# Recurrence to merge as one stage, a shared adaLN head, and table sets placed by hand, in a two-layer hybrid trunk on one core

## The chip, the core and the metric

One NeuronCore of a Trainium2 chip. Its engines run on their own queues and meet at semaphores: TensorE (PE in the profile; PEld is its weight load), VectorE (DVE), ScalarE (ACT), GpSimd (POOL) and SyncE (SP), which here only issues DMAs. The metric is the device time of one execution in microseconds. The kernel before takes 2727.4 us, the median of three runs (2726.47 to 2729.49).

## The reference

Two layers over 640 tokens of 1024 channels: 512 latent tokens and 128 context tokens, all in float32. Cut to what matters for the change:

```
for each layer:
  mod   = silu(cond) @ w_ada + b_ada               # adaLN: 6 x 1024 values, for c and c_ctx
  h     = rmsnorm(x) * (1 + sc1) + sh1
  parts = h @ w_in    # hq hi hff hfb hog | naq nak nav | mu mv | sq sk sv | gates
  A = rmsnorm_heads(hgrn(hq, hi, hff, hfb)) * g * silu(hog)   # chunked recurrence, both directions
  B = neighbourhood attention(naq, nak, nav) + context keys
  C = mu * (ws @ rmsnorm_groups(mv) + b)                      # mixer, in chunks of 128 tokens
  D = windowed attention(rope(sq), rope(sk), sv) + sink + context keys
  x = x + g1 * (sum_n sigmoid(gates_n) * (branch_n @ w_branch_n)) @ w_out
  x = x + g2 * hierarchical_moe(rmsnorm(x) * (1 + sc2) + sh2)
y = rmsnorm(x) * final_g
```

The keys and values of the context (nk, nv, sk, sv) and the recurrence's states are outputs too.

## The kernel before

**Layout.** Activations lie feature-major, 128 channels by 640 tokens: `x`, `h`, and `fm` with thirteen such tiles (hq, hog, naq, nak, mu, sq in pairs, sk). Token-major ones (hi, nav, mv, sv, the gates of the recurrence) lie in `tmr`. Weights stream through `ring`, four slots of 1 MB; SP loads pair p when pair p - 4 has been read (`layer`, L550), in an order fixed by `make_plan` at build time, and waits in that order.

**Jobs.** Most of PE's work is a list of jobs (`run_job`), job n in the PSUM slot n % 2 (banks 0-1 or 2-3). PE fills the slot, ACT or DVE empties it, and PE waits for the slot's last job but one. A layer is: `stats` (sums of squares by a matmul with ones, L621), `hgrn_in`, `hgrn`, `hgrn_out`, `mix_in`, `attention`, `merge`, `out`, `stats` again, router and sort, seven passes of a loop over the experts' blocks and an eighth, `back`. A matmul of float32 stands as two instructions in the trace.

**Recurrence.** `hgrn` runs ten units (five token tiles, two directions). In each unit's gaps PE does a `run_filler`: the projections nak, naq, sq, mu, in bank 6 (L647, L652).

**Between recurrence and merge.** `hgrn_out`: ACT squares branch A (L1139), PE sums over heads (L629), ACT takes logarithm and exponential (L1143, L1145), DVE scales (L1556). `mix_in`: nav, mv (token-major, L691), sk (L629), sv (L691), three rotations (`rope`: one matmul L702 and three DVE passes L1288 to L1291 each), and the mixer (`mlp`: L708, L1298, L1300) behind mv's norm (L1564, L1566, L1569). Then ACT issues four stores of the context's keys and values (L1196 to L1199).

**Attention.** Twenty tiles: neighbourhood (na) and window (swa), two head pairs each, four latent token tiles and a context tile (CT). A tile passes through: scores on PE into banks 0-3 (`s`, L920, L924); DVE adds bias or mask and copies them to one of three buffers, which frees the banks (L1591, L1592), and takes the row maximum (L1600); ACT's exponential with row sums (L1157); DVE's reciprocal (L1606); POOL scales (L1826); PE transposes into banks 4-6 (`t`, L936); ACT copies them out (L1166); PE multiplies with the values into bank 7 (`pv`, L952); DVE copies the output (L1611). The engines run it as a pipeline with the order written out: in `step` PE does s(step + 3), pv(step - 1), t(step); DVE the scores of tile step + 3 (which wait for t(step), the buffer's last reader), the reciprocal of step + 2 and the output of step - 1; ACT the exponential of step + 2 and the copy of step.

**Merge.** Per 128 output channels four gates and four projections; beside them DVE forms the next adaLN values as weighted sums over the ring's pairs (L1403, L1405), which PE closes with eight small matmul instructions a pair (L791). The first eight pairs of layer 0 have no merge ahead of them: `first_modulations` makes them on PE, sixteen products of two columns for each pair (L803), before anything else.

**Table sets.** ACT's functions live in sets; a load (ACT_TABLE_LOAD) stands before a function of another set, placed automatically.

Of the kernel before, what the change touches and what calls it, by code (L numbers as in the profile page):

```python
# [57 lines left out]
HEAD_PAIRS = 8  # L58
ADA_OPS = 12
# [23 lines left out]
class Filler:  # L83


    def __init__(self, kind, products):
        self.kind, self.products = kind, products


def make_plan():  # L90
# [30 lines left out]
    parts["hgrn_out"] = [Job("onorm", a) for a in range(2)]  # L121
    mix = tm("nav") + tm("mv")
    u = take(("in", COL["sk"]), ("in", COL["sv"]))
    mix += [Job("fm", ("sk", SK, 0), [u[0]]), Job("tm", ("sv", 0, LT, P), [u[1]]), Job("tm", ("sv", LT, TILES, P), [u[1]])]
    mix += [Job("rope", t) for t in (SK, SQ, SQ + 1)] + [Job("mlp", a) for a in range(2)]
    parts["mix_in"] = mix
# [46 lines left out]
    return units[:before], group_units, parts, start, read_by, sums, fillers, filled_by  # L173


UNITS0, UNITS_G, PARTS, START, READ_BY, ADA_PAIR, FILLERS, FILLED_BY = make_plan()
# [11 lines left out]
def filled(name, dst):  # L188

    return 1 + [n for n, f in enumerate(FILLERS) if f.kind == "lat" and f.products[0][:2] == (name, dst)][0]  # L190
# [101 lines left out]
OWN_STEPS = {"act": (7, 0), "dve": (609 - 8, 0)}  # L292


def build(nc, A):
    ctx = ExitStack()
    with ctx:
# [72 lines left out]
        osq = view(scr, 0, 2, T)  # L370
        ors = view(scr, 1280, 2, T)
        sbs = [view(scr, 2 * T * n, 2, T) for n in range(3)]
        pts = [view(scr, 6 * T, 2 * T), o[:, :, :].rearrange("p a t -> p (a t)")]
        mvsq = view(scr, 3203, TILES, BW)
# [72 lines left out]
        sums_ready = counted("sums_ready", N_ADA)  # L447
        ada_full = counted("ada_full", N_ADA, HEAD_PAIRS)
# [11 lines left out]
        fill_out = counted("fill_out", NU)  # L460
        b_full = counted("b_full", NU)
# [15 lines left out]
        osq_ready = counted("osq_ready", 2)  # L477
# [51 lines left out]
        def alone(eng):  # L529

            eng.sem_inc(passed)

        def read_out(l, pair, g=None):
# [3 lines left out]
            if pair in FILLED_BY:  # L537
                return fill_full.sem, fill_full.at(l, FILLED_BY[pair])
            value = job_full.at(l, READ_BY[pair])
# [7 lines left out]
        def _(sp):  # L547
# [41 lines left out]

            for pair in range(HEAD_PAIRS):  # L590
                if pair >= RING:
                    sp.wait_ge(ada_full.sem, pair - RING + 1)
                sp.dma_start(ring[:, pair % RING, :], A["ws"][DEPTH * DRAM_PAIRS + pair]).then_inc(arrived[pair % RING].sem, 16)
            for pair in range(RING):
                sp.wait_ge(ada_full.sem, HEAD_PAIRS - RING + pair + 1)
# [15 lines left out]
        def _(pe):  # L611
# [44 lines left out]

            def run_job(l, n, j, g=None):
# [35 lines left out]
                elif j.kind == "onorm":  # L693
                    pe.wait_ge(osq_ready.sem, osq_ready.at(l, j.arg + 1))
                    mm = product(dst, lambda k: c("block"), lambda k, a, b: osq[:, j.arg, a:b], 1)
                elif j.kind == "rope":
                    a = j.arg
                    if a == SK:
                        pe.wait_ge(*out_of(l, job_at("mix_in", "fm", ("sk", SK))))
                    else:  # L700
                        pe.wait_ge(fill_out.sem, fill_out.at(l, filled("sq", a)))
                    mm = pe.matmul(dst[:, 0:LAT], c("perm"), fm[:, a, 0:LAT], start=True, stop=True)  # L702
                elif j.kind == "mlp":
                    pe.wait_ge(v_ready.sem, v_ready.at(l, 1))
                    for gg in (2 * j.arg, 2 * j.arg + 1):
                        at = HD * (gg % 2)
                        for i in range(TILES):
                            mm = pe.matmul(dst[at:at + HD, i * P:(i + 1) * P], mv[:, i, gg * HD:(gg + 1) * HD],  # L708
                                           pa("ws", 4, P)[:, gg, :], start=True, stop=True)
# [1311 lines left out]
```

## Time and profile before

| | |
|---|---|
| median of 3 runs | 2727.4 us |
| the profiled execution | 2726.92 us, span 2725.3 us |
| PE busy | 2515.3 us (92%) |
| DVE / ACT / POOL busy | 1046.3 / 452.6 / 259.0 us |
| mean granted PE clock | 0.952 |
| ring loads | 312 of 1 MB, 5.0 us to landing (median) |

Stretches are times from the span's start. The head ends and the first projections begin at 87.3; the recurrence of layer 0 ends near 317, merge begins at 505, the expert blocks at 1012; layer 1 repeats it from 1390. A granted clock of 1.00 is 2.4 GHz, 0.50 is 1.2 GHz; a value between is the mean over the stretch.

### The profile page before, as it was taken

The page shows a single profiled execution, that of the slowest core. Times are in us where ns is not written, and L with a number is a line of the kernel's source. Part 1 is how long each engine was busy: PE and PEld are TensorE (multiplying, and loading weights), DVE is VectorE, ACT ScalarE, POOL GpSimd, SP SyncE. Part 2 cuts the span into 40 slices and gives each one's busy share as a digit, 9 for nine tenths or more (in the row PEclk, how much of TensorE's full clock was granted, in tenths as well). Part 3 has the DMA queues.
Part 4 walks back from the last instruction along what each step waited for, and adds up shares of the span by engine and source line. Part 5 has one row for each costly group of instructions (what it writes and reads, how often), then busy time and mean ns, then how long its engine had stood idle before and what let it go on. Part 6 is the DMA issues. An engine that isn't in the chain of part 4 may idle for free.

```text
span 2725.3 us, 36172 instructions
## 1 busy us (share of the span) xinstructions
PE 2515.3 (92%) x14124; PEld 1790.0 (66%) x14124; DVE 1046.3 (38%) x2165; ACT 452.6 (17%) x729; POOL 259.0 (10%) x415
## 2 busy tenths in 40 slices
PE   7999987899999979999969999679999998999994
PEld 7766665555555578888747667455555556878783
DVE  0557534455555121111135762535555522111112
ACT  0232214200000020101022222430000003110102
POOL 0035103100000010000001430310000000000000
PEclk9999987999999969999979999889999996999997
DMA  6410110133333128888831002003233321888882
GB/s 246 149 47 32 42 53 1 41 137 116 139 116 124 62 70 304 315 310 311 300 118 56 10 31 91 1 9 143 112 135 121 124 77 48 270 309 314 309 306 109
DMA packets 59172, 382.23 MB, mean 140 GB/s; under 512 B 7152, under 2 KB 9632, under 8 KB 18336
## 3 DMA queue, kind: packets, MB, share of 16 engines
q1 hardware_dynamic: 47376, 338.19, 34.6%
q0 software_dynamic: 7872, 30.48, 3.1%
q10 hardware_dynamic: 3792, 11.78, 1.1%
q8 instruction: 86, 1.41, 0.2%
q14 instruction: 46, 0.38, 0.0%
HBM read 363.10 MB, written 21.53 MB: 141 GB/s over the span
## 4 chain that ended last, share of the span: by engine, by line
PE 90%; DVE 3%; issue 3%; ACT 2%; DMA 1%; ACTq 0%; POOL 0%; DVEq 0%; POOLq 0%
PE ps L629 34%; PE ps L756 17%; PE ps L763 8%; PE ps L691 6%; PE ps L647 4%; PE ps L866 3%; PE ps L803 2%; PE ps L952 2%; PE ps L936 2%; PE ps L621 2%; PE ps L791 1%; PE ps L684 1%; PE ps L652 1%; PE ps L970 1%; PE ps L920 1%
## 5 line engine op out<-in xcount | busy, mean ns | idle before, releaser
L629 PE MATMUL ps<-h_sb,ring_sb 128*128 128x512 f32 (+1 forms) x2368 | 655.5, 435 | 0.0
L629 PEld LDWEIGHTS ps<-h_sb,ring_sb 128*128 128x128 f32 x2368 | 363.3, 191 | 283.5 <-issue 283.3
L756 PEld LDWEIGHTS ps<-scr_sb,ring_sb 128*128 128x128 f32 x4096 | 467.3, 192 | 33.3 <-issue 33.3
L756 PE MATMUL ps<-scr_sb,ring_sb 128*128 128x128 f32 x4096 | 467.9, 275 | 3.3 <-ACT scr_sb L1077 3.3
L1405 DVE SCALAR_TENSOR_TENSOR o_sb<-ring_sb,cond_sb,o_sb 128x256 f32<-128x256 f32 x672 | 296.0, 482 | 11.9
L763 PE MATMUL ps<-ring_sb,scr_sb 128*128 128x512 f32 x512 | 231.9, 595 | 1.2 <-DVE scr_sb L1319 1.2
L1331 DVE SCALAR_TENSOR_TENSOR fm_sb<-ps,cs_sb,fm_sb 128x1024 f32 (+1 forms) x48 | 61.6, 1284 | 289.2 <-PE ps L763 289.2
L691 PE MATMUL ps<-ring_sb,h_sb 128*128 128x256 f32 (+1 forms) x832 | 167.5, 364 | 4.6 <-ACT scr_sb L1145 4.6
L691 PEld LDWEIGHTS ps<-ring_sb,h_sb 128*128 128x128 f32 x832 | 147.9, 193 | 23.3 <-ACT scr_sb L1145 5.0
L1071 ACT ACTIVATE scr_sb<-ps 128x640 f32<-128x640 f32 x64 | 45.1, 705 | 682.5 <-PE ps L629 682.5
L763 PEld LDWEIGHTS ps<-ring_sb,scr_sb 128*128 128x128 f32 x512 | 92.3, 190 | 95.6 <-issue 94.0
L629 PE MATMUL ps<-tmr_sb,ring_sb 128*128 128x512 f32 (+1 forms) x512 | 142.9, 442 | 2.2 <-DVE tmr_sb L1310 2.2
L1308 DVE TENSOR_TENSOR scr_sb<-ps,scr_sb 128x640 f32<-128x640 f32 x48 | 39.6, 824 | 225.3 <-PE ps L629 225.3
L629 PEld LDWEIGHTS ps<-tmr_sb,ring_sb 128*128 128x128 f32 x512 | 78.9, 194 | 65.6 <-issue 63.3
L647 PE MATMUL ps<-h_sb,ring_sb 128*128 128x512 f32 x256 | 118.4, 605 | 0.0
L1085 ACT ACTIVATE scr_sb<-ps 128x256 f32<-128x256 f32 x64 | 24.6, 384 | 517.5 <-PE ps L756 517.5
L1319 DVE TENSOR_TENSOR scr_sb<-ps,scr_sb 128x256 f32<-128x256 f32 x64 | 27.2, 425 | 213.8 <-PE ps L756 213.8
L1757 POOL DMA_INDIRECT slot_rows<-tmr_sb,place_row_sb x10 | 9.8, 982 | 1002.5 <-DVE place_row_sb L1383 1000.1
L1826 POOL TENSOR_TENSOR scr_sb<-scr_sb,rinv_sb 128x1280 f32<-128x1280 f32 (+3 forms) x40 | 68.9, 1723 | 322.1 <-DVE rinv_sb L1606 322.1
L920 PE MATMUL ps<-fm_sb 64*128 64x512 f32 (+3 forms) x160 | 43.6, 629 | 55.5 <-DVE scr_sb L1592 48.2
L1515 DVE COPY_PREDICATED scr_sb<-msk_sb,ps 128x256 f32<-128x256 uint8 x140 | 73.2, 523 | 46.1 <-PE ps L860 23.1
L1275 DVE SCALAR_TENSOR_TENSOR x_sb<-ps,mod_sb,x_sb 128x512 f32<-128x512 f32 x64 | 31.6, 546 | 152.7 <-PE ps L629 118.8
(236 smaller groups left out, 2570.7 us busy)
## 6 DMA issues: line engine op xcount, KB each, us to landing
ring_sb<-ws SPq DMA_DIRECT2D x312, 1024.0 KB, 5.0
slot_y<-fm_sb POOLq DMA_DIRECT2D x16, 512.0 KB, 6.0
tmr_sb<-slot_rows POOLq DMA_DIRECT2D x14, 512.0 KB, 4.5
lpa_sb<-lpa ACTq DMA_DIRECT2D x2, 2562.0 KB, 8.6
slot_rows<-zeros POOLq DMA_DIRECT2D x8, 512.0 KB, 8.0
tmr_sb<-wb SPq DMA_DIRECT2D x8, 512.0 KB, 5.6
scr_sb<-wb SPq DMA_DIRECT2D x8, 512.0 KB, 5.7
x_sb<-xT ACTq DMA_DIRECT2D x1, 2560.0 KB, 19.5
```

The lines of the kernel that those rows point to most:

```text
L621: mm = pe.matmul(ps[:, b, 0:hi_ - lo], c("ones"), nsq[:, kt % 2, lo:hi_], start=(kt == 0), stop=(kt == KT - 1))
L629: mm = pe.matmul(dst[:, lo:hi_], w(k), src(k, lo, hi_), start=(k == 0), stop=(k == n_k - 1))
L647: mm = pe.matmul(ps[:, 6, :], w[:, k, :], h[:, k, 0:LAT], start=(k == 0), stop=(k == KT - 1))
L691: mm = pe.matmul(dst[:, (i - i0) * wide:(i - i0 + 1) * wide], h[:, k, i * P:(i + 1) * P], w[:, k, :], start=(k == 0), stop=(k == KT - 1))
L756: mm = pe.matmul(dst[:, ft * P:(ft + 1) * P], w[:, k, :], hb[:, k, :], start=(k == 0), stop=(k == KT - 1))
L763: mm = pe.matmul(dst[:, lo:lo + 512], ab[:, j.arg % 2, ft, :], w[:, ft, lo:lo + 512], start=(ft == 0), stop=(ft == 1))
L866: mm = pe.matmul(ps[:, score_bank(k, par), c0:c0 + HD].rearrange("p (n h) -> p n h", h=half), ex[v][rows, lev, a, :], q[:, :, 1 - d, :], s ...
L920: mm = pe.matmul(banks(2 * r, 2)[:, 0:n], fm[half[r], q, i * P:(i + 1) * P], fm[half[r], k, lo:hi_], start=True, stop=True)
L1331: dve.scalar_tensor_tensor(out=y, in0=slot(n), scalar=cs[:, g, e:e + 1], in1=y, op0=ALU.mult, op1=ALU.add).then_inc(*own.tell(*out_at(l, n ...
L1405: ins = dve.scalar_tensor_tensor(out=acc, in0=w[:, :, k, :], scalar=cond[:, k, w_:w_ + 1], in1=acc, op0=ALU.mult, op1=ALU.add)
L1515: ins = dve.copy_predicated(dst, m, both[:, :, c0:c0 + HD].rearrange("p e (n h) -> p e n h", h=half))
L1826: pool.tensor_tensor(p_, p_, rinv[:, w % 3, :].unsqueeze(2).to_broadcast([P, 2, n]), ALU.mult).then_inc(att_p.sem, 1)
```

## The change

- `hgrn_out` and `mix_in` are no jobs any more. Their matmuls form a list of fifteen groups, `LATE`, all in bank 7; `LATE_STEPS` gives each attention step its group, or half of one. A group starts when the one before it has been taken from the bank (`late_out`).
- Attention's outputs move from bank 7 to columns 256 to 383 of bank 6. Transposes use banks 4 to 6, so t(w) now also waits for the output copy of tile w - 1. In a step PE does s(step + 3), t(step), the late group, pv(step).
- Branch A's norm: one Square over both halves, four matmuls into banks 4 to 6, three logarithms, one exponential; DVE scales it in step -2. ACT's second copy (into `o`) waits for that.
- DVE's order in a step: the output of step - 1, the scores of step + 3, the reciprocal, then rotation or mixer of the late group. The mask on the neighbourhood bias (L1714) goes ahead of the forget gates. The four cache stores are issued by ACT at step 4.
- The order of the ring's pairs becomes nav, sk and sv, mv.
- Head: of eight adaLN pairs four (1, 3, 5, 7) are summed by DVE and closed by PE with eight small instructions; the order is 0, 2, 1, 3, 4, 6, 5, 7. `stats` of layer 0 stands behind the third pair, `stats` of the following layers behind `back`.
- ACT's table sets are loaded by hand, with one set for logarithm and exponential.

```diff
+LATE_STEPS = {-3: ((0, 0, 1),), -2: ((1, 0, 1),), -1: ((2, 0, 1),), 0: ((3, 0, 2),), 1: ((3, 1, 2),), 2: ((4, 0, 1),),
+              3: ((5, 0, 1),), 4: ((6, 0, 1),), 5: ((7, 0, 2),), 6: ((7, 1, 2),), 7: ((8, 0, 1),), 8: ((9, 0, 2),),
+              9: ((9, 1, 2),), 10: ((10, 0, 2),), 11: ((10, 1, 2),), 12: ((11, 0, 1),), 15: ((12, 0, 1),),
+              16: ((13, 0, 1),), 17: ((14, 0, 1),)}
+MLP_SQUARES, MLP_SCALE = 13, 14
...
-    mix = tm("nav") + tm("mv")
...
+    late += rows("nav", take(("tm", COL["nav"], 0), ("tm", COL["nav"], 1)), 256, ((0, 1), (2, 3), (4,)))
     u = take(("in", COL["sk"]), ("in", COL["sv"]))
+    late.append(Late("fm", ("sk", SK), [u[0]], KT))
+    late.append(Late("last", None, u, 2 * KT))
+    late += [Late("rope", SK, [], 1), Late("rope", SQ, [], 1)]
+    late += rows("sv", [u[1]], P, ((0, 1, 2, 3),))
+    late.append(Late("rope", SQ + 1, [], 1))
+    late += rows("mv", take(("tm", COL["mv"], 0), ("tm", COL["mv"], 1)), 256, ((0, 1), (2, 3), (4,)))
+    late += [Late("mlp", (a, (0, 1, 2, 3)), [], 8) for a in range(2)] + [Late("mlp_last", None, [], 4)]
...
+            def run_late(l, step):
+                for n, part, parts_ in LATE_STEPS.get(step, ()):
+                    f = LATE[n]
+                    if part == 0:
+                        pe.wait_ge(late_out.sem, late_out.at(l, n))
...
                     pe.wait_ge(att_p.sem, att_p.at(l, w + 1))
                     if w >= 1:
                         pe.wait_ge(att_t_out.sem, att_t_out.at(l, w))
+                        pe.wait_ge(att_o_out.sem, att_o_out.at(l, w))
...
-                            mm = pe.matmul(ps[HD * r:HD * (r + 1), 7, 0:P], w_,
+                            mm = pe.matmul(ps[HD * r:HD * (r + 1), 6, BW:BW + P], w_,
...
-                for step in range(-3, NAT + 1):
+                for step in range(-3, NAT):
                     if step + 3 < NAT:
                         s(step + 3)
-                    if 0 <= step - 1:
-                        pv(step - 1)
-                    if 0 <= step < NAT:
+                    if step == -3:
+                        branch_a_norm()
+                    if step == 0:
+                        pe.wait_ge(ors_ready.sem, ors_ready.at(l, 1))
+                    if 0 <= step:
                         t(step)
+                    run_late(l, step)
+                    if 0 <= step:
+                        pv(step)
...
             pe.wait_ge(cond_ready, 1)
-            first_modulations()
+            first_modulations(0, 2)
             pe.wait_ge(loaded, 16 * n_loads)
+            first_modulations(2, 3)
+            stats(0, 0)
+            first_modulations(3, HEAD_PAIRS)
             with pe.Fori(0, DEPTH) as l:
                 arrived_pairs.clear()
-                stats(l, 0)
                 run_part(l, "hgrn_in")
                 hgrn(l)
-                run_part(l, "hgrn_out")
-                run_part(l, "mix_in")
-                free_slots(l, START["merge"])
                 attention(l)
...
                 run_part(l, "back")
-            stats(DEPTH, 0)
+                stats(l + 1, 0)
...
+            dve.wait_ge(cond_ready, 1)
+            sum_first(0)
+            take_first(0)
+            sum_first(1)
+            take_first(1)
+            take_first(2)
+            sum_first(2)
+            take_first(3)
+            sum_first(3)
+            for n in range(4, HEAD_PAIRS):
+                take_first(n)
...
+                act.preload_act_table_set("natural_log_exp_and_others")
                 norm(l, 0)
```

`sum_first(m)` on DVE is sixteen passes over a pair's weights, each scaled by a column of the condition and added, like the sums beside merge.

## Rows read from the trace of the kernel before

**Rows 1.** The page, part 4: the chain that ended last, shares by engine.
```profile
PE 90%; DVE 3%; issue 3%; ACT 2%; DMA 1%; ACTq 0%; POOL 0%; DVEq 0%; POOLq 0%
```

**Rows 2.** Stretches: recurrence, projections, attention of layers 0 and 1; columns in the first line.
```profile
core 0: us, PE busy (x) PEld busy (x) DVE busy (x) ACT busy (x) POOL busy (x), PEclk, DMA share, GB/s
179.00:321.00 142.00, 139.53 (x1214) 95.44 (x1213) 97.79 (x258) 37.07 (x61) 61.54 (x135) 1.00 0.09 33
321.00:390.00 69.00, 62.66 (x323) 51.35 (x322) 17.32 (x21) 14.44 (x19) 0.00 (x0) 0.95 0.21 72
390.00:505.00 115.00, 80.16 (x576) 57.61 (x576) 51.82 (x105) 47.48 (x101) 34.42 (x20) 0.75 0.00 1
...
1705.00:1816.00 111.00, 72.71 (x577) 53.33 (x577) 53.13 (x107) 47.61 (x101) 34.43 (x20) 0.83 0.00 1
```

**Rows 3.** Timeline of PE (start, us, line, operation): recurrence's last matmuls, merge's first gate.
```profile
316.12 0.65 PE L887 MATMUL ps<-scr_sb,st_sb 64*64 64x128 f32 x8
...
505.17 8.92 PE L629 MATMUL ps<-h_sb,ring_sb 128*128 128x512 f32 x32
...
1634.07 0.65 PE L887 MATMUL ps<-scr_sb,st_sb 64*64 64x128 f32 x8
...
1815.93 8.92 PE L629 MATMUL ps<-h_sb,ring_sb 128*128 128x512 f32 x32
```

**Rows 4.** Stretches: a neighbourhood step and a window step, both at full clock.
```profile
419.16:425.30 6.14, 3.90 (x38) 2.86 (x38) 3.30 (x5) 2.97 (x6) 0.61 (x1) 1.00 0.01 3
...
475.39:479.89 4.50, 3.04 (x30) 2.21 (x30) 2.31 (x6) 2.33 (x5) 0.61 (x1) 1.00 0.00 0
```

**Rows 5.** The chain in order of time (start, us): nav and mv, sk, sv.
```profile
323.94 36.49 PE ps L691 x160
360.43 8.65 PE ps L629 x32
369.08 8.93 PE ps L691 x80
```

**Rows 6.** Timeline of PE in layer 1: two rotations, the mixer.
```profile
1695.77 1.88 PE L702 MATMUL ps<-fm_sb,cst_sb 128*128 128x512 f32 x4
...
1700.84 3.95 PE L708 MATMUL ps<-lpa_sb,tmr_sb 128*64 128x128 f32 x40 [0.81 <-DVE fm_sb L1291]
```

**Rows 7.** Timeline: DVE before the forget gates, mask, squares, rotation; ACT's copy.
```profile
108.01 0.96 DVE L1442 TENSOR_SCALAR tmr_sb<-tmr_sb 128x1280 f32<-128x1280 f32 x1 [14.51 <-ACT tmr_sb L1064]
...
317.54 3.88 DVE L1714 TENSOR_TENSOR lpa_sb<-lpa_sb,cst_sb 128x3584 f32<-128x3584 f32 x1
...
360.96 1.49 DVE L1564 TENSOR_TENSOR scr_sb<-tmr_sb 128x1280 f32<-128x1280 f32 x1 [31.13 <-ACT tmr_sb L1064]
...
378.91 0.69 DVE L1288 TENSOR_TENSOR fm_sb<-fm_sb,cst_sb 128x512 f32<-128x512 f32 x1 [11.54 <-PE ps L702]
...
425.30 1.24 ACT L1166 ACTIVATE o_sb<-ps 128x1280 f32<-128x1280 f32 x1 [1.23 <-PE ps L936]
```

**Rows 8.** Timeline of PE in the head: adaLN pairs, statistics, first projections.
```profile
16.16 54.77 PE L803 MATMUL ps<-cond_sb,ring_sb 128*128 128x2 f32 x256 [16.16 <-DVE cond_sb L1255]
...
70.80 11.36 PE L621 MATMUL ps<-scr_sb,cst_sb 128*128 128x512 f32 x32
...
87.33 16.77 PE L684 MATMUL ps<-ring_sb,h_sb 128*128 128x256 f32 x64 [5.17 <-ACT h_sb L1043]
```

**Rows 9.** The page, part 5: DVE's weighted sums beside merge (busy us, mean ns).
```profile
L1405 DVE SCALAR_TENSOR_TENSOR o_sb<-ring_sb,cond_sb,o_sb 128x256 f32<-128x256 f32 x672 | 296.0, 482 | 11.9
```

**Rows 10.** The ring's loads in the first 60 us, issue to landing.
```profile
DMA to landing us min/median/max: 4.6/5.1/19.3
```

**Rows 11.** Timeline, norm at the start of layer 1: statistics, table load, exponential.
```profile
1389.88 10.62 PE L621 MATMUL ps<-scr_sb,cst_sb 128*128 128x512 f32 x32 [2.82 <-issue]
...
1401.35 1.28 ACT L1035 ACT_TABLE_LOAD   x1
...
1402.64 0.74 ACT L1035 ACTIVATE scr_sb<-scr_sb 128x640 f32<-128x640 f32 x1
```

More of the change, by code:

```diff
@@ L58 @@
 HEAD_PAIRS = 8
+HEAD_ORDER = [0, 2, 1, 3, 4, 6, 5, 7]
+HEAD_SUMMED = [1, 3, 5, 7]
 ADA_OPS = 12
@@ L172, in make_plan @@
     filled_by = {x // 2: n + 1 for n, f in enumerate(fillers) for _, _, x in f.products}
[L173 to L176 removed]
+    late_by = {x // 2: n + 1 for n, f in enumerate(late) for x in f.units}
+    return units[:before], group_units, parts, start, read_by, sums, fillers, filled_by, late, late_by
+UNITS0, UNITS_G, PARTS, START, READ_BY, ADA_PAIR, FILLERS, FILLED_BY, LATE, LATE_BY = make_plan()
 PAIRS0 = len(UNITS0) // 2
@@ L185, with taken_at @@
 assert len(FILLERS) == len(HGRN_UNITS)
-def filled(name, dst):
-    return 1 + [n for n, f in enumerate(FILLERS) if f.kind == "lat" and f.products[0][:2] == (name, dst)][0]
+LATE_STEPS = {-3: ((0, 0, 1),), -2: ((1, 0, 1),), -1: ((2, 0, 1),), 0: ((3, 0, 2),), 1: ((3, 1, 2),), 2: ((4, 0, 1),),
[3 rows of a table added]
+MLP_SQUARES, MLP_SCALE = 13, 14
+def taken_at(step):
+    return [n for n, part, parts_ in LATE_STEPS.get(step, ()) if part == parts_ - 1]
 SUMMED = {pair: q for q, pair in ADA_PAIR.items()}
@@ L1137, in hgrn_norm @@
                 act.wait_ge(o_full.sem, o_full.at(l, NU))
-                for a in range(2):
-                    act.activation(osq[:, a, :], o[:, a, :], ACT.Square).then_inc(osq_ready.sem, 1)
-                for a in range(2):
-                    n = START["hgrn_out"] + a
-                    act.wait_ge(*full(l, n))
-                    act.activation(ors[:, a, :], slot(n)[:, 0:T], ACT.Ln, bias=eps[:, 0:1], scale=1.0 / HD).then_inc(*own.step())
-                    act.wait_ge(*own.last)
-                    act.activation(ors[:, a, :], ors[:, a, :], ACT.Exp, scale=-0.5).then_inc(job_out[n % 2].sem, 1)
+                act.wait_ge(s_ready.sem, s_ready.at(l, NU))
@@ new lines, in hgrn_norm @@
+                act.activation(osq, o[:, :, :], ACT.Square).then_inc(osq_ready.sem, 1)
+                act.wait_ge(onorm_full.sem, onorm_full.at(l, 1))
+                act.activation(osq[:, 0, :], banks(4, 2)[:, 0:T], ACT.Ln, bias=eps[:, 0:1], scale=1.0 / HD)
+                act.activation(osq[:, 1, LAT:T], ps[:, 5, P:2 * P], ACT.Ln, bias=eps[:, 0:1], scale=1.0 / HD)
+                act.activation(osq[:, 1, 0:LAT], ps[:, 6, :], ACT.Ln, bias=eps[:, 0:1], scale=1.0 / HD)\
+                   .then_inc(*own.step())
@@ new lines, in hgrn_norm, with take_late @@
+                act.wait_ge(*own.last)
+                act.activation(osq, osq, ACT.Exp, scale=-0.5).then_inc(ors_ready.sem, 1)
+            def take_late(l, step):
+                for n in taken_at(step):
+                    f = LATE[n]
+                    if f.kind not in ("tm", "fm", "last"):
+                        continue
+                    act.wait_ge(late_full.sem, late_full.at(l, n + 1))
+                    if f.kind == "tm":
+                        name, tiles, wide = f.arg
+                        act.activation(TM_DST[name][:, tiles[0]:tiles[-1] + 1, :],
+                                       ps[:, 7, 0:len(tiles) * wide].rearrange("p (i w) -> p i w", w=wide), ACT.Copy)\
+                           .then_inc(late_out.sem, 1)
+                    elif f.kind == "fm":
+                        act.activation(fm[:, SK, 0:LAT], ps[:, 7, :], ACT.Copy).then_inc(late_out.sem, 1)
+                    elif f.kind == "last":
+                        act.activation(fm[:, SK, LAT:T], ps[:, 7, 0:P], ACT.Copy)
+                        act.activation(sv[:, CT, :], ps[:, 7, P:2 * P], ACT.Copy).then_inc(late_out.sem, 1)
@@ L1147, in attention @@
             def attention(l):
-                for step in range(-3, NAT + 1):
+                for step in range(-3, NAT):
                     w = step + 2
@@ new lines, in attention, with outputs @@
+            def attention(l):
+                def outputs(w):
+                    b, j, i = ATT_PAIRS[w]
+                    dve.wait_ge(att_o_full.sem, att_o_full.at(l, w + 1))
+                    dve.tensor_copy(fm[:, (NAQ if b == "na" else SQ) + j, i * P:(i + 1) * P], ps[:, 6, BW:BW + P])\
+                       .then_inc(*own.tell(att_o_out, att_o_out.at(l, w + 1)))
+                for step in range(-3, NAT):
+                    if step >= 1:
+                        outputs(step - 1)
```

273 lines of the change are left out of this document (181 added, 92 removed).

## The prediction

> **What bounds the kernel now.** Four views, from coarse to fine. The chain of waits comes first: TensorE (PE) ends last for 90% of the span, so a saving off PE's path is worth nothing, and the question is where PE idles or does something it need not do [rows 1]. The stretches come next. In the recurrence PE is busy 139.5 of 142 us at a granted clock of 1.00; in the projections before attention 62.7 of 69 at 0.95; in attention itself only 80.2 of 115 (layer 0) and 72.7 of 111 (layer 1), and there the clock falls too, to 0.75 and 0.83 [rows 2]. So attention is where PE waits, and the waiting brings slow matmuls with it. The timeline of PE gives the stage's edges: from the end of the recurrence's last matmuls to merge's first gate it is 316.77 to 505.17 = 188.4 us in layer 0 and 1634.72 to 1815.93 = 181.2 us in layer 1 [rows 3]. Last, one attention step at full clock: of 6.14 us PE works 3.90, DVE 3.30, ACT 2.97 and POOL 0.61, so no engine is full; they take turns [rows 4]. PE's scores of the next tile wait until DVE has emptied the score banks, DVE waits for PE's transposes to free a buffer. That loop is what other PE work could fill.
>
> **Part 1: recurrence to merge as one stage.** Removed ahead of attention: nav, sk, sv, mv, three rotations, the mixer and the norm of branch A as jobs. All of it returns as fifteen groups in PSUM bank 7, run by PE after each step's transposes, and attention's outputs go to bank 6. PE's work is the same columns as before: nav and mv 36.49, sk 8.65, sv 8.93 [rows 5], three rotations at 1.88/2 each = 2.8, the mixer 3.95 [rows 6]; 60.8 us. The norm's 1280 columns at sk's rate (5120 columns in 8.65) are 2.2. Attention's own PE work at full clock: eight neighbourhood tiles at 3.90 and eight window tiles at 3.04 [rows 4]; the four context tiles have one key tile where a neighbourhood tile has five, so between 0.8 and 1.2, taken as 1.0. That is 31.2 + 24.3 + 4 = 59.5. In all 122.5 us of PE at full clock.
>
> To that come the waits that stay, step by step. A plain neighbourhood step with a group's part of some 3.6 us (a fifth of mv's 18.2, half of sk or sv) has PE 3.9 + 3.6 = 7.5 us against DVE's 3.30, so PE waits for nobody and the old turn-taking is covered: steps 0 to 2, 5, 6, 8 to 12, and the three fill steps -3 to -1, which hold nav's 18.2. What is left:
> - Start: PE must see the squares of branch A, behind DVE's last result and ACT's pass over 1280 elements, while only the first scores lie beside it: 1.5.
> - Rotation steps (3, 4, 7): DVE has 3.30 (2.31 where it takes a window tile) plus three passes of 0.69 [rows 4, 7], and only then copies the output on which the next transposes now wait. The change adds that wait because outputs and transposes share bank 6; behind it on PE stand the next group, the weighted sum and the scores. About 5.4 + 0.2 of hand-over, then the transposes, against 3.6 to 4.5 of PE: 2.3 + 2.2 + 1.2 = 5.7.
> - Steps 13 to 15 (squares, scaling, first mixer half): no large group for PE, and DVE has 2.31 plus 2 x 1.49, plus 1.49, plus 1.4 [rows 4, 7]: 3.3 + 2.6 + 0.9 = 6.8.
> - Steps 16 to 19: the weighted sum stands right behind ACT's copy (up to 1.24 [rows 7]), little between: 2.9.
>
> Waits 16.9. Hand-overs between semaphores, at the recurrence's 1.7% idle [rows 2]: 2. The clock is the open term. I take 0.95, the value of the stretch with the nearest PE share (62.7 of 69 [rows 2]); the stage would have 122.5 of some 141. So 122.5 / 0.95 + 16.9 + 2 = 147.8 us. Layer 0 saves 40.6, layer 1 33.4: 74.0. Ends: at 1.00 and without hand-overs 139.4, which saves 90.8; at layer 1's old 0.83 [rows 2] 166.5, which saves 36.6.
>
> What I cost at nothing here. The neighbourhood bias's mask (3.88 on DVE) moves ahead of the forget gates, into DVE's 14.51 of idle [rows 7]; without that cover it would delay the gates, which have PE's remaining projections beside them. The hand-over of bank 7 (ACT copies a group before PE may start the next) lies beside scores, transposes and the weighted sum; ACT is busy under half of a step. The wait for branch A's result before ACT's second copy has three fill steps ahead of it, some 25 us of PE. The four cache stores are now issued by ACT in step 4, in front of step 5's exponentials; ACT has 3 us of air in a step [rows 4]. On SP the ring is freed later: mv's slot after step 12 instead of ahead of attention, so a merge pair is loaded some 25 us before merge begins rather than earlier; the DMA share there is 0.00 [rows 2], nothing competes with it.
>
> **Part 2: head.** PE makes eight adaLN pairs in 54.77 us, 6.85 each or 0.214 per instruction, then the statistics in 11.36, and starts the projections 5.17 later at 87.33 [rows 8]. Now DVE sums four pairs and PE keeps four, with eight instructions for each summed one: 4 x 6.85 + 4 x 8 x 0.214 + 11.36 = 45.6 against 66.1. After PE's end DVE still adds the bias, builds the gain and normalises, as now; the reciprocal root is ready long before. I take 22 us. DVE needs 16 x 0.482 = 7.7 per pair [rows 9], two before and two beside the statistics and PE's own pairs; ring loads land within 19.3 us of issue [rows 10], about when PE and DVE come to them. Ends: 15, if DVE's sums or the loads are late, to 28, if the small matmuls and the statistics find the full clock.
>
> **Part 3: table sets and loop.** With one set for logarithm and exponential, the load between them disappears from four norms (the fifth is in the head, now covered): 4 x 1.28 = 5.1 [rows 11]. Silu and sigmoid sets are loaded while ACT waits for PE; if not, 1.28 each. The statistics move behind the last job of a layer, so PE's 2.82 of issue gap ahead of them [rows 11] falls beside ACT's and DVE's norm: 2.8.
> In the rows the exponential starts 0.01 after the load ends (1401.35 + 1.28, then 1402.64 [rows 11]). The Trainium skill, "ScalarE: Activation LUTs", section What ACT_TABLE_LOAD costs, puts about 2.66 us on every switch, load and drain; the trace shows only the load. By that page the four norms would give 10.6 and the sum would end 5.5 lower.
>
> **Sum.** 74.0 + 22 + 5.1 + 2.8 = 103.9, from the profiled execution's 2726.9: 2623 us. That execution lies 0.5 us under the median 2727.4 and inside its runs, so nothing is corrected.
>
> **Rivals.**
> A, the clock does as in attention before. At 0.75 the stage is 122.5 / 0.75 + 18.9 = 182.2: layer 0 saves 6.2, layer 1 loses 1.0, the rest saves 29.9: 2692. For it: the rotations and steps 13 to 19 still hold gaps of 1 to 3 us. Against: those gaps are in ten steps, the rest is filled with 512-column or 256-column products like those that ran at 0.95 to 1.00 [rows 2]. 6%.
> B, the moved work fills no gap, because the in-order PE queue ties it to the step's turns: attention stays 115 and 111, with 60.8 + 2.2 + 1.5 behind it: 179.5 and 175.5, saved 14.6 + 29.9: 2682. For it: one bank, one evacuation after another. Against: scores, transposes and sums lie between two groups. 7%.
> C, slower: one mechanism, the clock drops at the first rotation and stays at its lower level (1.2 GHz of 2.4), because at that level PE is never allowed back by full stretches. All at 0.5 the stage is 245 + 5 = 250, 130 more over both layers, 29.9 back: 2827. It decides from where the stage passes (188.4 + 181.2 + 29.9) / 2 = 199.8, a mean clock of 122.5 / 180.9 = 0.68. Against: in layer 0's attention, with much less PE work, the mean was 0.75. 3%.
> The Trainium skill, "TensorE: Matmul & The Clock Gate", Part 1, says that the low clock is the resting state and that activity releases it; the trace agrees in that the recurrence has 1.00 and attention 0.75, and by this rule the gap-filled steps go the forecast's way and steps 13 to 19 rival A's.
> D, the head gives almost nothing, because its sums wait for their weights or for DVE: 3 in place of 22: 2642. 6%.
>
> **Numbers.** Forecast 78%, with its own range 2600 to 2650: all lower ends (90.8 + 28 + 7.9 = 126.7) give 2600; D lies in it. The upper end of the clock term with 20 for the head (36.6 + 20 + 7.9) gives 2662. The range 2600 to 2664 leaves out A, B, C and a little of the forecast: about 18%. A difference within 0.2% (5.5 us) can't be told from none by a measurement of this kernel. Faster by more than that 0.96, within 0.01, slower 0.03.
>
> **What would show it.** Projections begin near 65 us in place of 87.33. From the recurrence's end to the first gate some 148 us in each layer, PE busy near 90% and a clock near 0.95, with dips only around the rotations and at the end. No table load inside a norm. If PE's scores still wait for DVE in steps 0 to 2 or 8 to 12, it is B; if PE is busy throughout and the clock low, A or C. The prediction is wrong if the time is over 2664, and right for wrong reasons if the head gives 40 and the stage 50.

## The result: 4.7% faster, more than forecast, at the lower end of the range

| | median of the runs (us) | ratio to before, 95% interval | profiled execution, its span (us) |
|---|---|---|---|
| before | 2728.44 (2726.47 to 2733.71) | 1 | 2726.9, 2725.3 |
| after | 2600.85 (2597.69 to 2602.27) | 0.9528 [0.9511, 0.9544] | 2601.23, 2599.6 |
| forecast | 2623, range 2600 to 2664 | 0.9617 | |

On the forecast's base of 2727.4 the ratio is 2598.7 us: a gain of 128.7 where 103.9 was forecast, and just below the range. The median itself, 2600.85, lies just inside it, as does a second set of five runs with 2601.65 (2601.23 to 2602.93), ratio 0.9538 [0.9514, 0.9563]: the time is at the range's lower end, and its distance from the forecast, more than 20 us, is what has to be explained.

**Where it came from**, from the two traces (spans 2725.3 - 2599.6 = 125.7):

| term | forecast | trace |
|---|---|---|
| stage, layer 0 (188.4 before) | 147.8, saves 40.6 | 141.2, saves 47.2 |
| stage, layer 1 (181.2 before) | 147.8, saves 33.4 | 142.6, saves 38.6 |
| head (first projections, 87.33 before) | saves 22 | start at 62.37, saves 25.0 |
| norms, loop and all the rest | 5.1 + 2.8 = 7.9 | 14.9 (what is left of 125.7) |

The chain of waits of the kernel after, shares by engine; PE had 90% [rows 1].

```profile
PE 92%; DVE 3%; issue 2%; ACT 2%; DMA 1%; POOL 0%; DVEq 0%; ACTq 0%; POOLq 0%
```

The stage of layer 0 as a whole, then up to attention's step 14 and from there on, and that of layer 1; columns as in [rows 2].

```profile
core 0: us, PE busy (x) PEld busy (x) DVE busy (x) ACT busy (x) POOL busy (x), PEclk, DMA share, GB/s
291.70:432.90 141.20, 122.47 (x903) 94.17 (x903) 72.29 (x130) 56.11 (x118) 37.78 (x20) 0.96 0.13 45
291.70:409.40 117.70, 105.40 (x757) 80.72 (x756) 60.24 (x103) 46.32 (x96) 30.85 (x16) 1.00 0.15 54
409.40:432.90 23.50, 17.07 (x148) 13.45 (x147) 12.05 (x27) 9.79 (x23) 6.93 (x4) 0.79 0.00 1
1552.38:1694.97 142.59, 124.26 (x904) 95.97 (x902) 72.30 (x130) 56.12 (x118) 37.78 (x20) 0.95 0.13 44
```

Read the second and third line against each other: over 117.7 us PE is busy 90% and the granted clock is 1.00; in the last 23.5 us, where of the late groups only the mixer's small ones are left, it is busy 73% and the clock is 0.79 (0.50 from 409.0 to 419.2). Before, attention alone had 0.75 [rows 2].

PE's timeline of the same stage: the plain step 1 (transposes, a part of sk, weighted sum in two rows, scores in two rows) up to the transposes of step 2, then rows of steps that waited. A bracket gives PE's idle time ahead of the row and who ended it.

```profile
325.01 1.28 PE L1013 MATMUL ps<-cst_sb,scr_sb 128*128 128x128 f32 x10
326.12 3.60 PE L716 MATMUL ps<-h_sb,ring_sb 128*128 128x512 f32 x8
329.65 1.09 PE L1027 MATMUL ps<-o_sb,tmr_sb 128*64 128x128 f32 x16
330.58 0.39 PE L1027 MATMUL ps<-o_sb,lpa_sb 128*64 128x128 f32 x4
330.90 1.13 PE L996 MATMUL ps<-fm_sb 64*128 64x512 f32 x4
331.86 0.39 PE L1000 MATMUL ps<-lpa_sb,fm_sb 64*128 64x128 f32 x4
332.18 1.31 PE L1013 MATMUL ps<-cst_sb,scr_sb 128*128 128x128 f32 x10
...
346.35 0.41 PE L1013 MATMUL ps<-cst_sb,scr_sb 128*128 128x128 f32 x2 [1.60 <-DVE fm_sb L1708]
...
352.28 1.28 PE L1013 MATMUL ps<-cst_sb,scr_sb 128*128 128x128 f32 x10 [2.46 <-DVE fm_sb L1708]
...
409.07 0.66 PE L1013 MATMUL ps<-cst_sb,scr_sb 128*128 128x128 f32 x2 [3.21 <-DVE fm_sb L1708]
...
411.08 0.70 PE L1027 MATMUL ps<-scr_sb,tmr_sb 128*64 128x128 f32 x4 [1.35 <-ACT scr_sb L1287]
```

In the whole timeline no plain step has a bracket but at its start, where a rotation step stands ahead of it: PE waits for nobody there. The brackets stand at the stage's start, in the rotation steps and the transposes behind them, and from step 13 on. The three transposes shown name L1708, DVE's copy of an attention output, as releaser; the last row waits for ACT's copy.

PE's timeline in the head: pairs made by PE (x64 are two pairs), summed pairs (x8 and x16), the statistics between them, the first projections; before in [rows 8].

```profile
16.26 13.81 PE L879 MATMUL ps<-cond_sb,ring_sb 128*128 128x2 f32 x64 [16.26 <-DVE cond_sb L1374]
29.93 1.85 PE L870 MATMUL ps<-cst_sb,o_sb 128*128 128x1 f32 x8
31.64 11.51 PE L659 MATMUL ps<-scr_sb,cst_sb 128*128 128x512 f32 x32
...
43.80 10.75 PE L879 MATMUL ps<-cond_sb,ring_sb 128*128 128x2 f32 x64
54.41 3.55 PE L870 MATMUL ps<-cst_sb,o_sb 128*128 128x1 f32 x16
62.37 16.66 PE L766 MATMUL ps<-ring_sb,h_sb 128*128 128x256 f32 x64 [4.41 <-ACT h_sb L1132]
```

### The profile page after: what moved, and what is told of

Same layout as the page of the kernel before. It is cut to its first block, busy times and chain, and to the rows that moved or that the text cites. A ratio compares the mean times of both kernels' runs of the same rounds, so it can differ in the third digit from the quotient of the medians.

```text
span 2599.6 us, 36028 instructions
## 1 busy us (share of the span) xinstructions
PE 2449.6 (94%) x14028; PEld 1737.6 (67%) x14028; DVE 1078.5 (41%) x2233; ACT 408.0 (16%) x700; POOL 265.5 (10%) x415
## 4 chain that ended last, share of the span: by engine, by line
PE 92%; DVE 3%; issue 2%; ACT 2%; DMA 1%; POOL 0%; DVEq 0%; ACTq 0%; POOLq 0%
PE ps L667 35%; PE ps L821 18%; PE ps L828 9%; PE ps L685 4%; PE ps L713 3%; PE ps L773 3%; PE ps L942 3%; PE ps L659 2%; PE ps L1013 2%; PE ps L856 1%; PE ps L766 1%; PE ps L690 1%; PE ps L1059 1%; PE ps L1027 1%; PE ps L879 1%
## 5 line engine op out<-in xcount | busy, mean ns | idle before, releaser
L667 PE MATMUL ps<-h_sb,ring_sb 128*128 128x512 f32 (+1 forms) x2304 | 639.6, 436 | 0.0
L667 PEld LDWEIGHTS ps<-h_sb,ring_sb 128*128 128x128 f32 x2304 | 354.3, 192 | 276.4 <-issue 276.3
L821 PEld LDWEIGHTS ps<-scr_sb,ring_sb 128*128 128x128 f32 x4096 | 467.3, 192 | 33.4 <-issue 33.4
L2003 POOL TENSOR_TENSOR scr_sb<-scr_sb,rinv_sb 128x1280 f32<-128x1280 f32 (+3 forms) x40 | 75.6, 1889 | 228.9 <-DVE rinv_sb L1747 228.9
L713 PE MATMUL ps<-ring_sb,h_sb 128*128 128x256 f32 (+1 forms) x448 | 88.5, 355 | 0.0
L713 PEld LDWEIGHTS ps<-ring_sb,h_sb 128*128 128x128 f32 x448 | 75.9, 195 | 8.8 <-issue 1.0
L685 PEld LDWEIGHTS ps<-h_sb,ring_sb 128*128 128x128 f32 x256 | 46.1, 190 | 48.9 <-issue 45.9
```

The source lines that it names most:

```text
L667: mm = pe.matmul(dst[:, lo:hi_], w(k), src(k, lo, hi_), start=(k == 0), stop=(k == n_k - 1))
L685: mm = pe.matmul(ps[:, 6, :], w[:, k, :], h[:, k, 0:LAT], start=(k == 0), stop=(k == KT - 1))
L713: mm = pe.matmul(ps[:, 7, (m // KT) * wide:(m // KT + 1) * wide], h[:, k, i * P:(i + 1) * P], w[:, k, :], start=(k == 0), stop=(k == KT - 1))
L821: mm = pe.matmul(dst[:, ft * P:(ft + 1) * P], w[:, k, :], hb[:, k, :], start=(k == 0), stop=(k == KT - 1))
L2003: pool.tensor_tensor(p_, p_, rinv[:, w % 3, :].unsqueeze(2).to_broadcast([P, 2, n]), ALU.mult).then_inc(att_p.sem, 1)
```

## Experiments

Theory **fill**: attention's turn-taking left PE idle; work put between its steps takes no time of its own and keeps the clock up. Rivals: the moved work fills nothing (B of the forecast); the new order of the weighted sum within a step did it; the small parts did it.

e1 to e4 ran on one chip, e5, e6, c1 and c2 on another, each beside the kernel before; the kernel after was measured again (2601.65) beside e7 and c3. Where a few us matter in the others, they are read from rows of the traces.

### e1_serial: the same groups, but not between the steps

```diff
-LATE_STEPS = {-3: ((0, 0, 1),), -2: ((1, 0, 1),), -1: ((2, 0, 1),), 0: ((3, 0, 2),), 1: ((3, 1, 2),), 2: ((4, 0, 1),),
...
-MLP_SQUARES, MLP_SCALE = 13, 14
+LATE_STEPS = {-3: tuple((n, 0, 1) for n in range(12)), -1: ((12, 0, 1), (13, 0, 1), (14, 0, 1))}
+MLP_SQUARES = MLP_SCALE = -2
```

> The changed kernel with its late groups no longer between the steps: groups 0 to 11 stand behind the first scores, the mixer's three groups before the first weighted sum; everything else (bank 7, tables, head) as changed. Theory fill (the gain of the stage comes from PE work that fills attention's turn-taking and with that keeps the clock up): the stage goes back to about 180 us in layer 0 and 176 in layer 1, the price of rival B, so about +36 and +33, some 2670 us in all, with the granted clock of the attention steps back near 0.75 to 0.85. Theory B (the moved work fills nothing; the stage gained from the shared norm, the tables and the removed jobs): within 10 us of the changed kernel, some 2600 to 2610.

Measured: 2693.97 us (2689.52 to 2714.98), ratio 0.9894 [0.9851, 0.9936], 92 more than after. The late groups (first line) and then attention (second line) of layer 0:

```profile
291.10:392.40 101.30, 72.83 (x350) 55.40 (x350) 28.25 (x34) 14.46 (x29) 5.04 (x2) 0.90 0.16 58
392.40:476.90 84.50, 56.83 (x554) 41.90 (x552) 44.03 (x96) 41.84 (x89) 29.76 (x18) 0.98 0.02 6
```

The stage is 185.8 us long (188.9 in layer 1) where after has 141.2 (142.6): the overlap is real and B falls. These 44.6 and 46.3 us are more than the 36 and 33 expected, as the groups in one bank, each waiting for the copy of the one ahead, need 101.3 us for 72.8 of PE. But one half of the expectation was wrong: the clock did not go back to 0.75, and attention, with nothing put into it, took 84.5 us where the kernel before needed 115 [rows 2]. Something else in the change had shortened attention's own steps. PE's timeline of such a step:

```profile
408.90 1.31 PE L1010 MATMUL ps<-cst_sb,scr_sb 128*128 128x128 f32 x10
411.54 1.09 PE L1024 MATMUL ps<-o_sb,tmr_sb 128*64 128x128 f32 x16 [1.33 <-ACT o_sb L1284]
412.46 0.39 PE L1024 MATMUL ps<-o_sb,lpa_sb 128*64 128x128 f32 x4
412.78 1.13 PE L993 MATMUL ps<-fm_sb 64*128 64x512 f32 x4
413.74 0.39 PE L997 MATMUL ps<-lpa_sb,fm_sb 64*128 64x128 f32 x4
```

From one step's transposes to the next is 5.16 us (408.90 to 414.06) against 6.14 [rows 4]. The weighted sum now stands between the transposes and the next scores, and covers DVE's score copies (1.23 and 0.41 us), for which the scores waited before; what is left is 1.33 us for ACT's copy.

### e5_before_order: the order alone, on the kernel before

```diff
-                for step in range(-3, NAT + 1):
+                for step in range(-3, NAT):
                     if step + 3 < NAT:
                         s(step + 3)
-                    if 0 <= step - 1:
-                        pv(step - 1)
-                    if 0 <= step < NAT:
+                    if 0 <= step:
                         t(step)
+                        pv(step)
```

DVE's copy of an output goes to the start of the next step, as in the kernel after.

> The kernel before with one thing of the change alone: PE makes a tile's weighted sum right behind its own transposes, in the same step, and DVE copies the output at the start of the next step. No work is moved into attention, head and tables are the old ones. Theory order (the serial kernel's attention has PE wait 1.3 us in a step of 5.2 where the kernel before has 2.2 in 6.1, and the full clock): attention falls from 115 and 111 to about 88 us, -26 and -24, some 2677 us, granted clock of attention above 0.9. Theory fill (steps get shorter only because late work lies between): within 10 us of the kernel before.

Measured: 2696.48 us (2682.01 to 2707.43), ratio 0.9891 [0.985, 0.9932], about 31 less than before (some 18 to 41 by the interval); a gain of a size between the two theories. In layer 1 attention takes 94 us (111 before), in layer 0 104.9 (115 before); that layer as a whole and two stretches in it:

```profile
389.90:494.80 104.90, 75.10 (x576) 53.96 (x576) 53.59 (x105) 46.95 (x101) 34.47 (x20) 0.79 0.00 1
410.00:454.00 44.00, 30.11 (x300) 22.29 (x296) 25.42 (x50) 23.24 (x48) 17.76 (x10) 1.00 0.00 1
454.00:475.00 21.00, 17.84 (x106) 13.25 (x106) 7.80 (x20) 7.79 (x19) 5.19 (x4) 0.52 0.00 1
```

At full clock the steps are 5.16 us as in the serial kernel, but the clock holds only from 410 to 454: it is low behind the first scores (waits of 1.66 us between them) and again from 454.7 on, behind a wait of 1.85. So the order is worth 1 us a step at full clock, and without filled steps around it part of that goes back to the clock.

### e7_fill_only: the fill alone, with the old order

```diff
+                    if 0 <= step - 1:
+                        pv(step - 1)
                     if step == -3:
...
-                    if 0 <= step:
+                    if 0 <= step < NAT:
                         t(step)
                     run_late(l, step)
-                    if 0 <= step:
-                        pv(step)
```

> The changed kernel with the old order of the weighted sum: PE makes it one step later, behind the next scores and ahead of its transposes; the late groups stay behind the transposes. With the order alone on the kernel before (-31 us) this makes the square of order and fill. Theory 'fill is enough' (late groups cover DVE's score copies, so only a wait of about 0.6 us for the output copy is left in each step, and the old turns in steps 13 to 19): +10 to +15 us in each layer against the changed kernel, some 2620 to 2632. Theory 'order and fill are two separate gains': the order's 31 us are lost again, some 2632 or more. Theory 'the order alone did it': little is left of the stage's gain, 2660 or more.

Measured: 2616.07 us (2611.2 to 2616.53), ratio 0.9584 [0.9554, 0.9614]: 14.4 more than the kernel after on the same chip (2601.65), less than any theory had. PE's waits by releaser, first the kernel after, then this one (us in total, times, longest):

```profile
PE ps L1013 <- DVE fm_sb L1708: 21.9, 17, 3.2
```

```profile
PE ps L1013 <- DVE fm_sb L1708: 30.0, 38, 2.7
PE ps L996 <- DVE scr_sb L1733: 9.9, 10, 1.5
```

With the late group behind the transposes, the scores wait for DVE (L1733) only ten times in both layers, in steps with too little to cover it; of the 38 waits for the output copy the 21 that the kernel after does not have are new, some 0.48 us each. So the two gains are not added: the order alone is worth 31 us on the kernel before, and 14 once the steps are filled. The fill is the larger part: with the old order it still saves all but these 14 of the 85.8 us that the two stages gave.

### e6_mv_out: less work in the filled steps

The kernel leaves out seven of the eight products that make mv.

```diff
-                            _, tiles, wide = f.arg
+                            name, tiles, wide = f.arg
                             k, i = m % KT, tiles[m // KT]
+                            if name == "mv" and k > 0:
+                                continue
```

> The changed kernel without seven of eight products of mv (its groups keep their places, copies and waits; mv is then not the reference's), 15.9 us of PE less in each layer. Theory 'PE is the bound of every plain step': the whole of it is saved, -32 us, some 2569. Theory 'the turn-taking of ACT and DVE is a floor just below' (steps 8 to 12 take 30.6 us here, 20.3 in the serial kernel): only 8 to 10 us of it in each layer, -16 to -20, some 2582; less still where PE's waits let the clock fall.

Measured: 2579.88 us (2579.51 to 2582.49), ratio 0.9475 [0.9442, 0.9508]: 21 to 22 less for 31.8 us less of PE work. Each layer's stage and merge is 10.3 shorter, not 15.9. So a third of mv lay in time that attention's turns take anyway: in steps 8 to 12 PE now waits for the copies of ACT (up to 0.89 us) and DVE, a floor some 2 us below the filled step.

### c1_gates and c2_dve_order: what the waits of the kernel after are worth

c1 brings PE work of merge into the last steps:

```diff
+GATE_STEPS = {13: ((0, range(0, 4)),), 14: ((0, range(4, 8)),), 17: ((0, ()),), 18: ((2, range(0, 4)),),
+              19: ((2, range(4, 8)),)}
...
                     run_late(l, step)
+                    early_gates(step)
                     if 0 <= step:
                         pv(step)
```

> The changed kernel with PE work of merge moved into attention's last steps: the first gate's latent half in steps 13 and 14 (bank 3), its context part in step 17, the second gate's latent half in steps 18 and 19; the first projection goes to banks 4 and 5. In all 9.2 us in steps 13 to 19, which have 10.5 us of PE waits and a clock of 0.79 from 409.4 on. Theory (the tail is short of PE work, and with it the clock): -6 to -9 us in each layer, some 2583 to 2589, and no stretch of half clock in steps 13 to 19. Rival (the tail is bound by DVE and ACT hand-overs whatever PE does): 0 to -4 us in all.

Measured: 2582.3 us (2577.88 to 2583.93), ratio 0.9477 [0.9443, 0.9512]. The last steps of layer 0 now run at full clock, with 89% PE:

```profile
402.70:438.70 36.00, 32.02 (x224) 20.35 (x222) 17.67 (x35) 12.87 (x28) 9.47 (x5) 1.00 0.06 25
```

Both latent halves and the context part, 4 x 3.60 + 2.05 = 16.4 us of PE, lie in the stage now (the expectation's 9.2 left the second half out), and the layers are 9.7 and 11.1 us shorter up to merge's end. The tail was short of PE work, as the theory had it. With the clock up the same work is also shorter: the mixer's first row, in the kernel after and here.

```profile
415.71 2.25 PE L730 MATMUL ps<-lpa_sb,tmr_sb 128*64 128x128 f32 x13
```

```profile
415.43 1.26 PE L733 MATMUL ps<-lpa_sb,tmr_sb 128*64 128x128 f32 x13
```

c2 changes what DVE does first:

```diff
                     if step >= 1:
                         outputs(step - 1)
+                    take_late(l, step - 1)
+                    if step == MLP_SQUARES:
+                        mlp_squares(l)
...
-                    take_late(l, step)
```

ACT makes mv's squares after its last copy of mv.

> The changed kernel with DVE's passes of the rotations, the mixer and mv's norm behind the next step's output copy instead of ahead of it, and with mv's squares made by ACT. Theory (the wait of the next transposes for the output copy, which stands behind these passes on DVE, is what rotation and squares steps cost: 1.60, 2.46, 0.83 and 3.21 us of PE in layer 0): -5 to -7 us in each layer, some 2587 to 2591. Rival (the passes then hold up DVE's score copies, and PE's next scores wait as long): 0 to -3 us in all.

Measured: 2584.04 us (2583.78 to 2587.16), ratio 0.9491 [0.9457, 0.9524]. DVE's timeline around step 13, first in the kernel after, then here:

```profile
405.74 1.47 DVE L1665 TENSOR_TENSOR odd_sb<-tmr_sb 128x1280 f32<-128x1280 f32 x1
407.24 1.49 DVE L1667 TENSOR_REDUCE vstat_sb<-odd_sb 128x20 f32<-128x1280 f32 x1
408.64 0.28 DVE L1708 COPY fm_sb<-ps 128x128 f32<-128x128 f32 x1
```

```profile
403.36 0.27 DVE L1710 COPY fm_sb<-ps 128x128 f32<-128x128 f32 x1
403.55 1.48 DVE L1674 TENSOR_TENSOR tmr_sb<-tmr_sb,vstat_sb 128x1280 f32<-128x1280 f32 x1
```

In the kernel after the output copy stands behind 3 us of squares, and the next transposes behind the copy (3.21 above); here the copy goes first and PE's wait is 0.43. The wait for ACT's copy there remains.

### c3_both: both together, faster than either alone

> The two improvements together: merge's gate products in attention's last steps and DVE's passes behind the next output copy. If they remove different waits their gains add: 18.5 + 16.8, some 2566 us. If they share steps 13 and 14 (each took the 3.2 us before the transposes of step 14 away) some 3 us per layer count once: some 2572. If DVE, now with nothing beside PE's filled steps, becomes the bound: no better than 2580.

Measured: 2570.69 us (2568.66 to 2573.45), ratio 0.9427 [0.9403, 0.9452], against 2601.65 of the kernel after on the same chip: 31 less, where c1 and c2 had 19 and 18. The expectation of shared steps (2572) holds: of the 3.21 us ahead of step 14's transposes c1 alone leaves 0.74 and c2 alone 0.43. Layer 0 from the recurrence's end to inside step 19, and PE's waits for the output copy:

```profile
291.60:431.00 139.40, 132.56 (x937) 98.02 (x938) 69.92 (x126) 58.97 (x121) 35.77 (x20) 1.00 0.12 43
```

```profile
PE ps L1025 <- DVE fm_sb L1745: 3.9, 8, 0.5
```

PE is busy 95% of it at full clock, and the transposes' 21.9 us of waits for that copy have become 3.9.

### e2, e3, e4: the small parts

e2 gives PE all eight pairs of the head (`HEAD_SUMMED = []`, natural order; the statistics stay between the pairs).

> The changed kernel with all eight adaLN pairs of the head made by PE again, in their old order; the statistics stay between the pairs. Theory of the forecast (the head gained because DVE took four pairs off PE): 4 x 6.85 - 4 x 8 x 0.214 = +20.5 us, projections near 83 us. Rival (the head's gain came from the statistics' place, its pairs are bound by their loads): +3 us or less, projections near 65 us.

Measured: 2621.53 us (2620.22 to 2622.14), ratio 0.9603 [0.9577, 0.963]; the projections start at 82.54, 20.2 later:

```profile
48.11 30.02 PE L879 MATMUL ps<-cond_sb,ring_sb 128*128 128x2 f32 x160
82.54 12.69 PE L766 MATMUL ps<-ring_sb,h_sb 128*128 128x256 f32 x48 [4.41 <-ACT h_sb L1132]
```

That is the 20.5 of the sum; no row of the pairs has a wait for a load, so PE bound them.

e3 puts the statistics back to the loop's top, and behind the pairs in the head.

```diff
-            stats(0, 0)
...
+                stats(l, 0)
                 run_part(l, "hgrn_in")
...
-                stats(l + 1, 0)
+            stats(DEPTH, 0)
```

> The changed kernel with the first norm's statistics at the loop's top again (and after the loop for the last norm), so in the head they stand behind all eight pairs. Theory loop gap: the issue gap of about 2.8 us comes back between the layers and once before the last norm, and the head's statistics (11.5 us of PE) fall behind the pairs, beside less DVE work: +3 to +3 and +2 to +6, so +6 to +11 us together. Rival (the gap was hidden anyway, the time between layers shrank by the clock alone): +2 us or less.

Measured: 2609.51 us (2608.08 to 2610.44), ratio 0.9558 [0.9536, 0.9581], 8 more than after. The projections start at 65.88, 3.5 later, and between the layers the gap is back:

```profile
1317.62 2.71 PE L659 MATMUL ps<-scr_sb,cst_sb 128*128 128x512 f32 x5 [3.20 <-issue]
```

e4 takes the table loads written into the kernel out, so that each function brings its own again.

```diff
-                act.preload_act_table_set("natural_log_exp_and_others")
                 norm(l, 0)
```

(and so at every other place)

> The changed kernel without any table load of its own: each function brings its set as in the kernel before, so a load of 1.28 us stands again between logarithm and exponential of every norm. Theory of the forecast: four norms on the path, +5.1 us; the branch norm and the mixer's norm in the stage +1 to +3 each layer, as attention's steps wait for both; in all +7 to +11. Rival (loads hidden beside PE's work): within 2 us of the changed kernel. If every switch costs 2.66 us as the page on activation tables has it, +15 or more.

Measured: 2608.84 us (2607.57 to 2610.08), ratio 0.9557 [0.9535, 0.958], 7.2 more than the kernel after (2601.65). ACT in the first norm of layer 1:

```profile
1319.67 1.28 ACT L1121 ACT_TABLE_LOAD   x1
1321.09 0.79 ACT L1121 ACTIVATE scr_sb<-ps,eps_sb 128x640 f32<-128x640 f32 x1
1321.90 1.28 ACT L1123 ACT_TABLE_LOAD   x1
1323.20 0.74 ACT L1123 ACTIVATE scr_sb<-scr_sb 128x640 f32<-128x640 f32 x1
```

Two loads stand in each norm; the first lies beside the end of the statistics, the second on the path. In the two norms behind the merge, router's start comes 1.29 later in each, in the last norm it is 1.35 to the end of the span. From the recurrence's end to merge's end the layers are 0.4 shorter and 1.0 longer: the loads of branch A's and mv's norm are hidden.

## Why the forecast was right and where it failed

**The bound and the filling** were forecast rightly: filled plain steps have PE waiting for nobody, and rotation steps and steps 13 to 19 have the waits. No rival came: A (clock 0.75), C (0.5) and D (head 3) are refuted by the rows above, and B by the plain steps without waits and by e1.

**The step that failed is PE's own time in the stage's sum, 122.5 / 0.95 = 128.9.** PE was busy 122.47 us in layer 0, its slow matmuls included, and 124.26 in layer 1: 6.5 and 4.7 too much, together 11.2 of the 11.8 us that the stage gave beyond the forecast. Both factors were mis-sized.
- The work at full clock. In 409 to 420 PE's groups take some 3.5 us longer than the same groups do in c1 at full clock, so the work was an estimated 122.5 - 3.5 = 119.0, and 3.5 less than priced. The 3.90 of a neighbourhood step came from [rows 4], where PE waits inside the step and the end of each row ahead of a wait counts. In the filled step 1 the same work goes from 325.01 to 326.12 and from 329.65 to 332.18: 3.64. The window tiles, all priced at 3.04, took 2.07, 2.78 and 3.02 in steps 10 to 12.
- The clock. Dividing by 0.95 added 6.4 us to each layer; 3.5 and an estimated 5.3 were paid. The stage's mean clock was near what was forecast, 0.96 and 0.95, but it does not spread evenly over the work: it was 1.00 for 117.7 us of layer 0, and the slow stretch stands at the end, where PE is busy least (layer 1 has a second one, 3.4 us in a rotation step). A mean over time is no divisor for the work.

So some 7 of the 11.2 us are the work and 4 the clock. The price of the stage at full clock that stood as an end in the forecast (139.4) was nearer to 141.2, in part by luck: its work was 3.5 too long and its clock cost 3.5 too short.

**The waits were right as a sum, near in their parts.** Forecast 16.9 and 2 for hand-overs, 18.9; the stage of layer 0 has 141.20 - 122.47 = 18.7 idle. From the brackets: start 1.69 (1.5 forecast), rotation steps 0.47 + 1.60 + 0.49 + 2.46 + 0.47 + 0.83 = 6.3 (5.7), steps 13 to 15 0.90 + 3.21 + 1.35 + 0.91 = 6.4 (6.8), steps 16 to 19 4.2 (2.9 and the hand-overs). c2 shows the mechanism named for the rotations, the output copy behind DVE's passes: with the copy first, 1.60 + 2.46 + 0.83 behind the rotations of layer 0 become 0.52. Not all of it is gained, as 1.14 and 0.56 of new waits for the rotations' own results stand there instead.

**What the forecast did not see in the stage** is the order: it took the turn-taking of [rows 4] as given and covered, but the change also shortens the turns themselves (e1, e5). It altered the sum little, since plain steps were priced as PE-bound; without it, as e7 shows, each plain step has 0.48 us more of waits. For the rival B, priced with attention at 115 and 111, it meant that the price couldn't come true: e1 took 84.5 for it.

**Head**: 22 forecast, 25.0 measured. The sum's 20.5 for the four pairs is 20.2 in e2. The rest is the statistics' place (3.5 in e3), most of it by the clock: behind the statistics the second two pairs ran in 10.75 us, where the first two took 13.81, and in e3, without the statistics ahead of them, 13.79. In the kernel after, 31 of their 64 instructions take 3.4 us, up to the clock's fall to 0.50 at 47.2; the others take 0.2 us each, like those of the first pairs. (The 1.00 that the profile gives for the first pairs stands ahead of the trace's first record of the clock, at 37.0.) The end at 28 had allowed for this.

**Norms and loop**: 7.9 forecast, 14.9 left in the trace. The tables were priced right on the path (4 x 1.28; 1.29, 1.29 and 1.35 in e4), and the Silu and Sigmoid loads are hidden as forecast; of e4's 7.2 some 2 lie elsewhere. The loop's 2.8 came out dearer, as the gap also slows the statistics behind it: between the layers the statistics begin 3.3 us sooner behind the layer's last products and take 8.84 us, 10.62 before [rows 11], together 5.1. (e3, without its 3.5 in the head, is 8 - 3.5 = 4.5 for this.) The norms come to 5.3 in the traces. The rest was not in the sum: 1.7 is a stretch of 3.4 us at half clock in the second merge of the kernel before, not there after; 1.5 lies in layer 0's router and sort, 0.9 in layer 1's projections and recurrence, and 0.4 is scattered. Their causes were not tested. By the page "ScalarE: Activation LUTs" of the Trainium skill, section What ACT_TABLE_LOAD costs, every switch would be about 2.66 us, by which an estimate for e4 is +10.6 on the four norms; the trace has 1.28 and then 0.02 until the exponential starts (0.01 in [rows 11]), and e4's 7.2 in all is below it.

**The range** ended at 2600 because it was the sum of all lower ends, and the stage's and the head's were almost reached together while norms, loop and the rest went 7 us past their 7.9.

## What to carry to other kernels

When work moves into the gaps of an in-order engine, price the gaps twice: with the new order of the old instructions alone, and with the fill; they overlap (the order gave 31 us alone and 14 with the fill). Take the work of a step from a stretch where the engine doesn't wait (3.64 us here, where a step with waits showed 3.90). Price a clock by stretches, full where nothing waits and open where gaps follow each other (0.98 over e1's attention, 0.79 over e5's), rather than dividing all work by the mean of a neighbouring stage. A fill that ends before its host does left a tail with waits and a low clock here; work of the following stage is what fills it (c1), and on the helping engine the result that the next step waits for must go ahead of passes that nobody waits for (c2).

## What the runs showed of the hardware

The granted clock of attention did not go with the busy share alone. In e1, attention holds 0.98 over 84.5 us at a busy share of 67%; in e5 nearly the same steps stand at the lower of the two levels (1.2 of 2.4 GHz) from 393 to 410, at the upper one up to 454 with a busy share of 68%, and have 0.52 in the 21 us after that, with PE busy 85%. Nor did one wait decide it: in e5 a wait of 1.85 us stood ahead of the fall at 454.7, while one of 1.81 at 432 left the clock up, as did those of 1.33 in every step of 5.16; and in e1 the clock was at the lower level from 377 to 387, in a wait of 10.62 us, and up again before attention began at 392.4. What decides was not settled here. The Trainium skill, "TensorE: Matmul & The Clock Gate", Part 1, has the lower level as the default that activity releases; the head agrees with that, where the first pairs run at the pace of the lower level (0.2 us an instruction) and the pairs behind the statistics begin at 0.11.

A gap can cost clock as well as its length: between the layers, the first five matmul instructions of the statistics took 0.54 us each behind 3.20 us without work, where the clock was 0.63; without the gap the first thirteen took 0.30, at 1.00.

```profile
1311.59 3.85 PE L659 MATMUL ps<-scr_sb,cst_sb 128*128 128x512 f32 x13
```

This row is the kernel after; e3's stands above.
